# A fused hybrid decoder block on 8 cores: merge steps, output rows and first input loads put at other places in the order of steps

### What does this kernel compute?

```python
def hybrid_layer(x, ...):                       # x: 16 x 2048 x 1024, float32
    xn = rms_norm(x, g_pre)
    proj = xn @ w_in                            # 1024 -> 7 x 1024 + 2 x 4
    r_x, r_z, m_x, m_z, m_o, m_i, m_f, gate_r, gate_m = split(proj)
    u = causal_dwconv(r_x)                      # 4 taps
    h_r = rg_lru(u, headwise(u, w_a), headwise(u, w_x), lam)      # a scan over time
    y_r = h_r * silu(r_z)
    c = silu(causal_dwconv(m_x))
    q, k, v = headwise(c, w_q), headwise(c, w_k), headwise(m_x, w_v)   # 4 heads of 256
    h_m = mlstm_chunkwise(q, k, v, m_i, log_sigmoid(m_f))         # chunks of 128
    h_m = norm_per_head(sigmoid(m_o) * h_m) * g + skip * c
    y_m = h_m * silu(m_z)
    y = sigmoid(gate_r) * (y_r @ w_branch_r) + sigmoid(gate_m) * (y_m @ w_branch_m)
    return x + rms_norm(y @ w_out, g_post)
```

### What was edited?

It has five parts. (1) The gate step GR of the last merge chunk moves from the first gap of the fourth period to the last gap of the third. (2) The four output row steps of the fourth period move from gaps 4, 5, 6, 7 to gaps 3, 4, 6, 7. (3) The second tile's four input row tiles get four buffers and their loads are issued during the first tile's first two periods; the small head weights of the first tile are loaded in three pieces, two of them later, and the big weights that were behind them go ahead; the first input row goes ahead of the constants; the first diagonal matrices (DM) are made earlier. (4) After the last tile, GM and GR steps of the first merge chunks are put between the last period's closing steps, with a second pair of gate buffers (c32). (5) In the last tile's output, VectorE adds the residual, half a row tile at a time, in place of GpSimd, and each half is stored by itself; the last residual rows go into u32. Also, step LC goes ahead of the fifth gap. The declarations of semaphores are left out here.

```diff
@@ -109,7 +109,7 @@
     if t > 0:
         merge = [(k, t - 1, d, 0) for d in range(KC) for k in ("GM", "GR", "BM", "BR")]
         counts = ((2, 0, 2, 2, 2, 0, 0, 1, 1, 2), (2, 1, 1, 2, 1, 0, 0, 0, 0, 1),
-                  (2, 1, 1, 2, 2, 0, 0, 0, 0, 1), (0, 1, 1, 1, 0, 0, 0, 0, 0, 0))
+                  (2, 1, 1, 2, 2, 0, 0, 0, 0, 2), (0, 1, 1, 0, 0, 0, 0, 0, 0, 0))
         done = sum(sum(c) for c in counts[:h])
         for gap, n in zip(gaps, counts[h]):
             for _ in range(n):
...
@@ -141,8 +141,10 @@
     if h == 3 and t > 0:
         p = t - 1
         for s in range(NSUB):
-            gaps[4 + s] += [("WO", p, s, 0), ("WO", p, s, 1), ("WM", p, s, 0)]
-            gaps[5 + s] += [("WY", p, s, 0)]
+
+            at = (3, 4, 6, 7)[s]
+            gaps[at] += [("WO", p, s, 0), ("WO", p, s, 1), ("WM", p, s, 0)]
+            gaps[at + 1] += [("WY", p, s, 0)]
     return gaps
 
 
...
@@ -194,9 +196,9 @@
     yield ("KB", t, h, 1)
     yield ("VV", t, h, 1)
     yield ("RA", t, h, 0)
+    yield ("LC", t, h, 0)
     yield from gaps[4]
     yield ("MO", t, h, 1)
-    yield ("LC", t, h, 0)
     yield ("L0", t, h, 0)
     yield from gaps[5]
     for s in range(1, NSUB):
...
@@ -215,13 +217,13 @@
 
 def steps(NT):
 
+    yield ("DM", -1, 3, 0)
     yield ("X1", 0, 0, 0)
     for s in range(NSUB):
         if s < NSUB - 1:
             yield ("X1", 0, 0, s + 1)
         yield ("X2", 0, 0, s)
         yield ("X3", 0, 0, s)
-    yield ("DM", -1, 3, 0)
     yield ("DR", -1, 3, 0)
     yield ("GA", 0, 0, 0)
     yield ("MX", 0, 0, 0)
...
@@ -241,19 +243,25 @@
     yield ("GM", p, 0, 0)
     yield ("RB", *prev, 0)
     yield ("E1", *prev, 0)
+    yield ("RZ", *prev, 0)
+    yield ("GR", p, 0, 0)
+    yield ("RY", *prev, 0)
     yield ("EH", *prev, 0)
+    yield ("GM", p, 1, 0)
+    yield ("GR", p, 1, 0)
+    yield ("ET", *prev, 0)
     yield ("RB", *prev, 1)
-    yield ("RZ", *prev, 0)
-    yield ("RY", *prev, 0)
-    yield ("ET", *prev, 0)
     yield ("RZ", *prev, 1)
     yield ("RY", *prev, 1)
-    yield ("GR", p, 0, 0)
     yield ("BM", p, 0, 0)
+    yield ("GM", p, 2, 0)
     yield ("BR", p, 0, 0)
-    for d in range(1, KC):
+    yield ("BM", p, 1, 0)
+    yield ("BR", p, 1, 0)
+    for d in range(2, KC):
         for k in ("GM", "GR", "BM", "BR"):
-            yield (k, p, d, 0)
+            if (k, d) != ("GM", 2):
+                yield (k, p, d, 0)
     for s in range(NSUB):
         yield ("WO", p, s, 0)
         if s > 0:
...
@@ -561,15 +569,25 @@
     def x_rows(k):
 
 
-        if k < 4:
-            return (xt[:, k, :] if k < 3 else obuf[:]), ld_x[k], 16
-        return xt[:, 0, :], ld_x[0], 16 * (k - 2)
+        if k < 8:
+            return (xt[:, k % 4, :] if k % 4 < 3 else obuf[:]), ld_x[k % 4], 16 * (k // 4 + 1)
+        return xt[:, 0, :], ld_x[0], 16 * (k - 5)
 
     def res_rows(k):
 
 
+        if k == 4 * NT - 1:
+
+            return 3, 0
         t, s = divmod(k, 4)
         return ((1, 2 * t), (2, t), (0, t), (1, 2 * t + 1))[s]
+
+    def res_buf(b):
+        return xt[:, b, :] if b < 3 else u32[:].rearrange("p a b -> p (a b)")
+
+    def gates_of(t, i):
+
+        return c32 if t == NT - 1 and i % 2 == 1 else trm
 
     def yr_slot(t, c):
         return (KC * t + c) % NYR
...
@@ -649,7 +667,8 @@
             elif st == "QW":
 
                 q.wait_ge(ld_head0, 80)
-                q.wait_ge(ld_heads, 80 if i > 0 else 0)
+                q.wait_ge(ld_head1, 80 if i > 0 else 0)
+                q.wait_ge(ld_heads, 80 if i > 1 else 0)
                 for e in range(2):
                     b = empty_bank("qw", 2 * g + e)
                     for kc in range(2):
...
@@ -887,12 +906,17 @@
             elif st == "GM":
                 q.wait_ge(pe_gm, 8 * t + i + 1)
                 q.wait_ge(pe_gt, 2)
-                q.wait_ge(v_y1, 8 * t + i)
-                q.act(trm[:, 0, :], bank(BANK["gm", t, i]), AF.Tanh, scale=0.5).then_inc(a_tf, 1)
+                if t < NT - 1:
+                    q.wait_ge(v_y1, 8 * t + i)
+                else:
+
+                    q.wait_ge(p_scm, 8 * NT)
+                    q.wait_ge(v_y1, 8 * t + i - 1)
+                q.act(gates_of(t, i)[:, 0, :], bank(BANK["gm", t, i]), AF.Tanh, scale=0.5).then_inc(a_tf, 1)
             elif st == "GR":
                 q.wait_ge(pe_gr, 8 * t + i + 1)
-                q.wait_ge(v_yT, 8 * t + i)
-                q.act(trm[:, 1, :], bank(BANK["gr", t, i]), AF.Tanh, scale=0.5).then_inc(a_tf, 1)
+                q.wait_ge(v_yT, 8 * t + i if t < NT - 1 else 8 * t + i - 1)
+                q.act(gates_of(t, i)[:, 1, :], bank(BANK["gr", t, i]), AF.Tanh, scale=0.5).then_inc(a_tf, 1)
             elif st == "WO":
                 m = 8 * t + 2 * i + s
                 q.wait_ge(pe_wo, m + 1)
...
@@ -1081,25 +1105,34 @@
                 q.wait_ge(pe_bm, m + 1)
                 q.wait_ge(a_tf, 16 * t + 2 * i + 1)
                 q.wait_ge(v_yT, m)
-                q.stt(y1[:], trm[:, 0, :], 1.0, bank(BANK["bm", t, i]), ALU.add, ALU.mult).then_inc(v_y1, 1)
+                q.stt(y1[:], gates_of(t, i)[:, 0, :], 1.0, bank(BANK["bm", t, i]), ALU.add, ALU.mult).then_inc(v_y1, 1)
             elif st == "BR":
                 m = 8 * t + i
                 q.wait_ge(pe_br, m + 1)
                 q.wait_ge(a_tf, 16 * t + 2 * i + 2)
-                q.stt(trm[:, 1, :], trm[:, 1, :], 1.0, bank(BANK["br", t, i]), ALU.add, ALU.mult).then_inc(v_y2, 1)
+                gr = gates_of(t, i)[:, 1, :]
+                q.stt(gr, gr, 1.0, bank(BANK["br", t, i]), ALU.add, ALU.mult).then_inc(v_y2, 1)
                 q.wait_ge(v_y1, m + 1)
                 q.wait_ge(v_y2, m + 1)
                 q.wait_ge(pe_wo, 8 * t)
-                q.tt(yT[:, i, :], y1[:], trm[:, 1, :], ALU.add).then_inc(v_yT, 1)
+                q.tt(yT[:, i, :], y1[:], gr, ALU.add).then_inc(v_yT, 1)
             elif st == "WY":
                 k = 4 * t + i
                 osl = i % 2
                 q.wait_ge(ld_gpost, 16)
                 q.wait_ge(p_rs2, k + 1)
-                q.wait_ge(p_out, k)
+                q.wait_ge(p_out, min(k, 4 * NT - 4))
                 for hf in range(2):
+
+                    q.wait_ge(v_res, 2 * (k - 4 * NT + 4) - 1 + hf if k > 4 * NT - 4 else 0)
                     q.stt(obuf[:, hf * 512:(hf + 1) * 512], bank(BANK["wo", t, i, hf]), rs2[:, osl:osl + 1],
                           gpost_bc[:, hf * 512:(hf + 1) * 512], ALU.mult, ALU.mult).then_inc(v_ob, 1)
+                    if t == NT - 1:
+                        b, used = res_rows(k)
+                        res = res_buf(b)[:, hf * 512:(hf + 1) * 512]
+                        q.wait_ge(ld_res[b], 16 * (used + 1))
+                        q.wait_ge(v_ob, 2 * k + hf + 1)
+                        q.tt(res, obuf[:, hf * 512:(hf + 1) * 512], res, ALU.add).then_inc(v_res, 1)
 
 
     def gpsimd_program(eng):
...
@@ -1149,15 +1183,9 @@
                     q.cp(wif[:, :, 32:36], wif32[:, :, 4:8]).then_inc(p_wif, 1)
                 elif k == 3:
 
-                    small = ((wqT, wqkv_d[0]), (wkT, wqkv_d[1]), (wv[:], wqkv_d[2]), (wa[:], wgate_d[0]),
-                             (wx[:], wgate_d[1]))
                     for dst, src in small:
                         q.dma(dst[:, 0:2], src[:, 0:2]).then_inc(ld_head0, 16)
                     for ld in ahead[4:10]:
-                        first_weights(*ld)
-                    for dst, src in small:
-                        q.dma(dst[:, 2:8], src[:, 2:8], max_dma_last_dim=4096).then_inc(ld_heads, 16)
-                    for ld in ahead[10:]:
                         first_weights(*ld)
             elif st in ("DM", "DR"):
 
...
@@ -1190,6 +1218,16 @@
                     q.wait_ge(v_C, 2 * (4 * (gn - 4) + 4))
                     q.wait_ge(a_C, 4 * (gn - 4) + 4)
                     q.memset(Cst[:, gn % 4, :, :], 0.0).then_inc(p_c0, 1)
+                if st == "DR" and gn == 0:
+
+                    for ld in ahead[10:]:
+                        first_weights(*ld)
+                    for dst, src in small:
+                        q.dma(dst[:, 2:4], src[:, 2:4]).then_inc(ld_head1, 16)
+                elif st == "DM" and gn == 1:
+
+                    for dst, src in small:
+                        q.dma(dst[:, 4:8], src[:, 4:8], max_dma_last_dim=4096).then_inc(ld_heads, 16)
             elif st == "SC":
                 for e in range(2):
                     m = 2 * g + e
...
@@ -1216,7 +1254,7 @@
                 q.wait_ge(p_m2, 2 * k + 2)
                 q.wait_ge(v_ob, 2 * k - 2)
                 q.tt(rs2[:, osl:osl + 1], ms2[:, osl:osl + 1], neghalf[:, 0:1], ALU.pow).then_inc(p_rs2, 1)
-            elif st == "WY":
+            elif st == "WY" and t < NT - 1:
                 k = 4 * t + i
                 q.wait_ge(v_ob, 2 * k + 2)
                 b, used = res_rows(k)
...
@@ -1253,7 +1291,7 @@
 
             if k < 4 * NT:
                 if k >= 4:
-                    q.wait_ge(a_xs, k)
```

(43 more changed lines are left out.)

### What did one profiled run look like?

How to read it: one execution, slowest core, us unless ns; L and a number is a source line. 1 busy time by engine, 2 the same in 40 slices (tenths; PEclk the granted TensorE clock), 3 DMA queues, 4 the chain that set the end, 5 groups by cost and what they waited for, 6 DMA issues and landing times.

```text
span 1646.3 us, 27537 instructions; the slowest of 8 cores (1624.4 to 1646.3 us)
## 1 busy us (share of the span) xinstructions
PE 1516.2 (92%) x8645; PEld 800.6 (49%) x8800; DVE 1003.9 (61%) x2260; ACT 1046.5 (64%) x1732; POOL 496.3 (30%) x1167
## 2 busy tenths in 40 slices
PE   4879898999999999998999999999999989999795
PEld 2444454544555455554555445554455545555342
DVE  3467665666666566675657666665666655666622
ACT  4667756676577666765667765776667755666511
POOL 7343333333222341224222232222402233220303
PEclk9899899999999999999999999999999999999998
DMA  9997387678444374435644365443844355433653
GB/s 179 191 188 182 81 197 175 158 159 273 157 142 133 106 261 129 137 103 160 225 119 141 116 218 167 139 125 88 277 122 140 110 162 185 137 115 121 211 188 112
DMA packets 129414, 260.51 MB, mean 158 GB/s; under 512 B 14456, under 2 KB 16504, under 8 KB 129272
## 3 DMA queue, kind: packets, MB, share of 16 engines
q1 hardware_dynamic: 115928, 235.69, 45.9%
q0 software_dynamic: 13344, 23.07, 9.7%
HBM read 244.02 MB, written 37.75 MB: 171 GB/s over the span
## 4 chain that ended last, share of the span: by engine, by line
PE 66%; DMA 11%; ACT 10%; issue 5%; DVE 4%; POOL 2%; SPq 2%; POOLq 0%; DVEq 0%; ACTq 0%
PE ps L585 63%; DMA wbf<-s_ring 6%; DMA s_ring<-wbf 3%; DMA s_ring<-wbig 2%; ACT s_hn L63 2%; ACT L63 2%; ACT s_c L63 2%; SPq L87 2%; ACT s_ubf L63 1%; ACT s_u L63 1%; DVE s_ti L74 1%; PE ps L615 1%; PE ps L673 1%; DVE s_obuf L74 1%; POOL s_xt L66 1%
## 5 line engine op out<-in xcount | busy, mean ns | idle before, releaser
L585 PE MATMUL ps<-s_xnT,s_ring 128*128 128x512 bf16 x2975 | 702.4, 383 | 17.3 <-DMA s_ring<-wbig 6.7
L585 PEld LDWEIGHTS ps<-s_xnT,s_ring 128*128 128x128 bf16 x3072 | 297.1, 98 | 345.5 <-issue 21.8
L63 ACT ACT_TABLE_LOAD x114 | 146.3, 1283 | 84.9 <-PE ps L585 82.4
L66 POOL TENSOR_TENSOR s_rs<-s_epsv,s_neghalf 128x4 f32<-128x4 f32 x32 | 42.7, 1335 | 384.6 <-DVE s_epsv L74 384.5
L63 ACT ACTIVATE s_trm<-ps 128x512 f32<-128x512 f32 x128 | 74.9, 600 | 101.6 <-PE ps L585 100.3
L585 PE MATMUL ps<-s_ring,s_yT 128*128 128x512 bf16 x512 | 121.7, 389 | 16.2 <-DMA s_ring<-wbf 13.0
L585 PE MATMUL ps<-s_ymT,s_ring 128*128 128x512 bf16 x484 | 118.4, 387 | 14.3 <-ACT s_trm L63 12.8
L585 PE MATMUL ps<-s_ring,s_xnT 128*128 128x256 bf16 x1024 | 124.0, 275 | 0.1
L585 PE MATMUL ps<-s_yrT,s_ring 128*128 128x512 bf16 x484 | 117.5, 379 | 1.8
L63 ACT ACTIVATE s_to_<-ps 128x512 f32<-128x512 f32 x64 | 38.2, 597 | 126.6 <-PE ps L585 126.6
L74 DVE SCALAR_TENSOR_TENSOR s_Cst<-s_Cst,s_dlt,ps 128x2 f32<-128x2 f32 (+1 forms) x256 | 110.6, 474 | 9.9 <-ACT s_Cbf L63 9.8
(11 more groups left out here) (156 smaller groups left out, 2685.5 us busy)
## 6 DMA issues: line engine op xcount, KB each, us to landing
s_ring<-wbf SPq DMA_DIRECT2D x624, 256.0 KB, 3.2
s_xt<-x SPq DMA_DIRECT2D x63, 512.0 KB, 4.9
s_ring<-wbig POOLq DMA_DIRECT2D x80, 256.0 KB, 7.0
wbf<-s_ring SPq DMA_DIRECT2D x80, 256.0 KB, 6.1
out<-s_xt SPq DMA_DIRECT2D x32, 512.0 KB, 6.6
s_yT<-wqkv POOLq DMA_DIRECT2D x2, 384.0 KB, 28.1
s_obuf<-x SPq DMA_DIRECT2D x1, 512.0 KB, 9.8
s_gpost_bc<-gpost SPq DMA_DIRECT2D x1, 512.0 KB, 24.1
```

The costliest lines, as they stand in the source:

```text
L63: return self.on(self.eng.activation(out, in_, func, **kw))
L66: return self.on(self.eng.tensor_tensor(out, a, b, op))
L585: return q.on(eng.matmul(out, lhsT, rhs, start=start, stop=stop))
```

### How fast was the old version?

| | before |
|---|---|
| time, median of 3 runs | 1645.06 us (1638.05 to 1653.11) |
| the profiled execution: its own time / span of its slowest core | 1648.62 us / 1646.3 us |
| spans of the eight cores | 1624.4 to 1646.3 us |
| busy: PE, DVE, ACT, POOL | 1516.2, 1003.9, 1046.5, 496.3 us |
| PE busy in 0 to 120 us of the span (first tile) | 81.8 us |
| granted TensorE clock in 60 to 90 and in 90 to 120 us | 0.83 and 0.89 of full speed |
| PE busy in 1540 to 1560 us, granted clock there | 13.7 of 20 us, 0.83 |
| PE busy in 1620 to 1647 us | 7.9 of 27 us |

### What was predicted before the run?

TensorE, busy 92% of the span, was taken to bound the steady tiles. Gains of 11 us (first tile), 11 (steady tiles), 6 and 6 (end) sum to 34, less 2 for collisions: 1613 us, range 1596 to 1632.

### What happened to the run time?

Change in run time: -0.69%.

| | before | after |
|---|---|---|
| median of 19 runs | 1643.34 us | 1633.10 us |
| ratio after / before, 95% interval | | 0.9931 [0.9908, 0.9953] |
| profiled execution, span of the slowest core | 1646.3 us | 1626.8 us |
| median span of the eight cores in it | 1636.3 us | 1616.7 us |

The change makes the kernel faster by 0.7%, some 11 us; 32 us were forecast, and 1633.1 us lies above the range.

A forecast was written before the change was run, and what follows sets the result against it.

The forecast's parts named there:

- The first tile: First tile: input row buffers and later small loads remove holds on weight stores and ring loads; 11 us gain.
- the end: After the last tile: gate projections in TensorE's idle time give 6 us, VectorE adding halves 6 us.
- The earlier gate step: Steady tiles, fourth period: removes about 8 of 12.8 us that TensorE waits for ScalarE's gate tanh.
- The spread: Steady tiles: spread output rows remove 3 of 13.8 us of TensorE's ring-load waits, mostly at the output rows.
- argued for a slower kernel: First tile limited by bytes, gap 3 rows lacking weights in seven tiles, about 4 us each: 1661 us; slower: 0.05.
- The 2 us set aside for new collisions: Whole kernel: 2 us subtracted from the 34 us sum of gains for new collisions.

### Why was the prediction wrong: the spread rows wait for each other?

The main cause: the output rows moved from gaps 4, 5, 6, 7 to 3, 4, 6, 7 cost 19 to 31 us, where the prediction had counted a gain of 3. With only that edit undone the kernel ran at 0.974 of before instead of 0.9931 (0.9765 against 0.988, side by side on one chip). The rows in gaps 3 and 4 stand so close that the second needs the first one's bank of PSUM, the memory that TensorE writes to, before VectorE has scaled the first out of it. TensorE waits 3.34 us in the fourth period of six tiles and 1.95 in the last, and with small waits of the same kind 24.6 us on the slowest core, against 3.5 before; behind 39 of 48 such waits of 3.34 us the next 16 matmuls took 4.9 to 6.6 us in place of 3.62, at a lower granted clock. Over the third to seventh tile of the eight cores a fourth period took 57.1 us on the mean with the spread and 53.5 us with the rows put back: all waits of TensorE in it came to 4.95 and 2.83 us, and the time lost to the clock (the share not granted, times the length) 2.23 and 0.50 us, so that some 2 of the 3.6 us are waits and most of the rest is clock.

Point by point, as the prediction had it:

- The first tile would give 11 us, by the input rows no longer holding the weight stores and by later small loads; the end 12 us, by gate projections in TensorE's idle time and by VectorE's halves. Right: with the spread and the earlier gate step undone, so that only these two were left, the kernel ran at 0.9855 [0.9816, 0.9895], 24 us (17 to 30) against 23 forecast. In its profile the first two tiles are 13.5 us shorter (392.6 to 379.1), the last tile's work 4.9 and the output's tail 7.8. The two waits of 12.05 and 8.06 us on stores of cast weights left the chain that ended last, and the bytes to move were no limit that took the gain back. How the first tile's gain divides among its edits (four buffers, small loads later, first row first) was not measured.
- The earlier gate step would remove 8 of 12.8 us. The mechanism was right and the term too small: all of that wait went, and the step was worth 19 us by the ratios, 14.4 us by the median core's span of one execution each (a kernel with the spread and this step undone, against one with the spread alone undone). Between these two the time lost to the clock in a fourth period fell too, from 1.36 to 0.50 us.
- The spread would remove 3 of 13.8 us of ring-load waits. This is the step that failed. The ring-load wait did fall, between 200 and 1530 us from 11.7 to 3.1 us. But the prediction asked only whether the rows would find their weights loaded, also where it argued for a slower kernel, and not whether they would find a free bank. What it needed was in the code and in the trace of before: five banks in turn, two for each row step, and the scaling of the first rows 5.0 us after their last matmul (1335.71 us to 1340.74 in the seventh tile's fourth period, lines below), while in the new place TensorE has only some 2.4 us of other work (1128.5 to 1130.9 us in the sixth tile's fourth period of the changed kernel) before the second rows.
- The 2 us set aside for new collisions fell short by a factor of ten: one collision alone cost 19 to 31 us.

The lines of before on the third point (start us, us, instruction, idle before and its releaser):

```profile
1332.09 3.62 PE L585 MATMUL ps<-s_ring,s_yT 128*128 128x512 bf16 x16
...
1340.74 1.39 DVE L74 SCALAR_TENSOR_TENSOR s_obuf<-ps,s_rs,s_gpost_bc 128x512 f32<-128x512 f32 x2
...
1341.53 1.90 PE L585 MATMUL ps<-s_ring,s_yT 128*128 128x512 bf16 x8 [0.24 <-DVE s_obuf L74]
```

That VectorE's line, and not the norm's chain over ScalarE and GpSimd, sets the wait is shown by moving one scan: with VectorE's 1.27 us scan of the next tile's gates put behind the second rows and the rows still spread, the wait fell to 1.94 us and the kernel to 0.9798 of before. In one such period of the changed kernel the norm of the first rows is ready at 1130.5 us, and their scaling starts at 1133.41 us, behind two products and the scan. The Trainium skill, "DVE: scalar operands, raw-bit mode, write accounting and state across instructions", section 5 ("Flops that outlive an instruction"), says that VectorE's queue is one in-order queue. By that rule the ready scaling waits for whatever was queued ahead of it; the trace agrees, with these 2.9 us.

The spread with the gate step, put alone on the kernel before, gave 1.0017 [0.9974, 1.006]: what the gate step gains, the spread takes. So the sum that came about is 24 us from the ends, 14 to 19 from the gate step, less 19 to 31; 7 to 24 us, and 11 and 20 us were measured in the two comparisons of the kernels before and after the change. These terms are steps along one row of kernels, from before to the change, so that they give the sizes and their sum is no further proof.

### What carries over to other kernels?

Before steps are moved closer in an in-order program with few accumulation banks, count the bank groups between them: if the second step takes the first one's bank, the time from the first step's last matmul to its read-out, with all that the reading engine has queued ahead of it, must be covered by other work on TensorE. A wait that is taken away (here ring loads at the output rows, 1.13 us in a fourth period with the rows put back and 0.23 with the spread) is no gain until it is seen which wait ends last in its place. When several edits are timed together, the stages and one run with a single edit undone tell which of them pays.

### What did the runs show of the hardware?

A wait on TensorE cost more than its length. Behind one wait of 3.34 us 16 matmuls of 128x512 took 5.17 us in place of 3.62, at a mean granted clock of 0.76 in 1135 to 1140 us. Not every wait did this: behind 39 of 48 waits of 3.34 us on the eight cores the 16 matmuls took 4.9 to 6.6 us and behind nine 3.63; behind waits of 1.94 us, with the gate scan moved, they took 5.31 us in 13 cases of 56 and 3.63 in the others. The Trainium skill, "TensorE: Matmul & The Clock Gate", Part 1, says that the throttled clock is the default state and activity releases it; the trace agrees as far as it goes: 1.00 in the busy stretch ahead of one such wait, 0.50, the lower level of 1.2 GHz, from 1134.1 to 1137.3 us, at its end and behind it.
